# Forgetting attention in pairs of heads, half-width levels and gates moved ahead in linear attention

## The diff under test

The forgetting attention takes two heads in a step (16 steps). Scores of both go into two of three rotating banks, one after the other on the 64-row halves of the same tile. The two halves are transposed one after the other through one bank, and the value matmuls of the two halves alternate; both heads of a pair have their output in one bank. The reciprocal of both sums is one instruction, the convolution's taps are taken 6 per step in place of 2, and the layer norm's stages sit at new step numbers. In the linear attention the level matmuls take only the columns of later halves as moving operand (64 of 128 per chunk) and VectorE's predicated copy writes only those; the masks are packed to half width. The gate's logits are issued after key units 0 and 1 in place of 1 and 2. One unit of the output gate is projected before the first head, and each head's gate work is one unit ahead.

```diff
-FOX_LAG = 2
-FOX_S, FOX_T, FOX_O = (4, 5), 0, (1, 2)
+FOX_S, FOX_T, FOX_O = (4, 5, 2), 0, 1
-OUT_FILL = 28
+OUT_FILL = 17
-TAPS = 2
+TAPS = 6
...
+        FP = [Y[:, 5:8, :], TMP[:, 0:3, :]]
+        FT = [TMP[:, 6:8, :], GT[:, 2:4, :]]
         def fox_steps():
-            return [(h, qt, P * (qt + 1)) for h in range(8) for qt in range(TT)]
+            return [(p, qt, P * (qt + 1)) for p in range(4) for qt in range(TT)]
...
+            def fox_transposes(j, half):
+                if j == 0 and half == 0:
+                    pe.wait_ge(sem("m1_v_read"), nth("m1_v_read", 4))
+                else:
+                    pe.wait_ge(sem("fox_tcopy"), nth("fox_tcopy", 2 * j + half))
+                pe.wait_ge(sem("fox_probs"), nth("fox_probs", 2 * j + half + 1))
+                for kb in range(fox[j][2] // P):
+                    last = nc.tensor.transpose(B[FOX_T][:, kb * P:(kb + 1) * P], FP[half][:, j % 3, kb * P:(kb + 1) * P], IDENT[:])
+                last.then_inc(sem("fox_trans"), 1)
+
+            for i in range(len(fox) + 3):
                 if i < len(fox):
+                    p, qt, kl = fox[i]
...
+                    if i:
+                        pe.wait_ge(sem("fox_exp"), nth("fox_exp", 2 * i - 1))
+                    banks = [B[FOX_S[(2 * i + half) % 3]] for half in range(2)]
+                    for half in range(2):
+                        r = slice(64 * half, 64 * half + 64)
+                        mm(banks[half][:, 0:kl], Q[r, p, qt * P:(qt + 1) * P], K[r, p, 0:kl], start=True, stop=False)
+                    for half in range(2):
+                        mm(banks[half][:, 0:kl], BF[0:72, 3 + 2 * p + half, :], CUM3[:, 0:kl], start=False, stop=False)
+                        mm(banks[half][:, kl - P:kl], BF[:, 0, :], BF[:, 1, :], start=False, stop=True).then_inc(sem("fox_scores"), 1)
+                j = i - 2
+                if 0 <= j < len(fox):
+                    fox_transposes(j, 0)
                 if i >= OUT_FILL:
                     next(out_filler, None)
-                elif i % 4 != 3:
+                else:
                     next(filler, None)
+                if 0 <= j < len(fox):
+                    fox_transposes(j, 1)
+                j = i - 3
...
                     for kb in range(kl // P):
+                        for half in range(2):
+                            h = 2 * p + half
+                            last = mm(B[FOX_O][64 * half:64 * half + 64, qt * P:(qt + 1) * P], V[:, kb, h * 64:(h + 1) * 64],
+                                      FT[half][:, j % 2, kb * P:(kb + 1) * P], start=(kb == 0), stop=(kb == kl // P - 1))
                     last.then_inc(sem("fox_pv"), 1)
...
+                if i < 6:
+                    next(filler, None)
...
-                if j == 1:
+                if j == 0:
                     pe.wait_ge(sem("c_gk_read"), nth("c_gk_read", 1))
                     gate_logits(0)
                     gate_logits(1)
-                if j == 2:
+                if j == 1:
                     gate_logits(2)
                     gate_logits(3)
...
-                    lhs = TMP[:, 2 + (7 * h + l - 1) % 2, cs] if l else K[:, h, cs]
-                    rhs = TMP[:, 2 + (7 * h + l - 1) % 2, cs] if l else Q[:, h, cs]
-                    last = mm(B[m % 2][:, cs], lhs, rhs, start=True, stop=True)
+                    if l == 0:
+                        last = mm(B[m % 2][:, cs], K[:, h, cs], Q[:, h, cs], start=True, stop=True)
+                    else:
+                        s = LEVELS[l - 1]
+                        qk = TMP[:, 2 + (7 * h + l - 1) % 2, cs]
+                        later = qk.rearrange("p (b w) -> p b w", w=2 * s)[:, :, s:2 * s]
+                        last = mm(B[m % 2][:, c * P // 2:(c + 1) * P // 2].rearrange("p (b w) -> p b w", w=s), qk, later, start=True, stop=True)
...
+            fill()
+            fill()
             for h in range(4):
                 fill()
...
+                    s = LEVELS[l - 1]
+                    n = P // (2 * s)
+                    m = GM[:, l, 0:P // 2].rearrange("p (b w) -> p b w", w=s).unsqueeze(1).to_broadcast([P, TT, n, s])
+                    at = TMP[:, 4 + h, :].rearrange("p (c b w) -> p c b w", c=TT, w=2 * s)[:, :, :, s:2 * s]
+                    src = bank[:, 0:S // 2].rearrange("p (c b w) -> p c b w", c=TT, w=s)
                     dve.wait_ge(sem("gla_at"), nth("gla_at", 8 * h + l))
                     done(v.copy_predicated(at, m, src).then_inc(sem("gla_at"), 1), "gla_at")
...
+            read_gate(0)
+            silu_gate(0)
             for h in range(4):
-                read_gate(2 * h)
+                read_gate(2 * h + 1)
...
-                silu_gate(2 * h)
+                silu_gate(2 * h + 1)
...
-                read_gate(2 * h + 1)
-                silu_gate(2 * h + 1)
...
+                if h < 3:
+                    read_gate(2 * h + 2)
...
+                if h < 3:
+                    silu_gate(2 * h + 2)
```

More of the change, by code:

```diff
@@ L73 @@
 COUT_BANKS = (0, 1, 2, 6, 3, 4, 5, 7)
-TAPS = 2
[L75 to L83, removed]
+TAPS = 6
+MK_READ = (2, 5)
+MV_READ = (9, 13)
+LN_SUM = (6, 9)
+LN_STAT = (7, 10)
+LN_XC = 8
+LN_SQ = 8
+LN_RSQRT = 10
+LN_NORM = 11
+LN_AFF = 11
 FAMILIES = {
@@ L110 @@
     "tcopy": [("fox_tcopy", 32), ("mem_tcopy", 16), ("dif_tcopy", 16)],
-    "pv": [("fox_pv", 32), ("mem_pv", 16), ("dif_pv", 16)],
+    "pv": [("fox_pv", 16), ("mem_pv", 16), ("dif_pv", 16)],
     "high": [("u_high", 4), ("mem_high", 4), ("sub_high", 4), ("gla_high", 8)],
@@ L294, in build @@
         CUM = TMP[0:8, 5, :]
-        YTAIL = Yf[:, 2560:2560 + 2 * S].rearrange("p (t n) -> p t n", n=S)
+        YTAIL = Yf[:, 0:2 * S].rearrange("p (t n) -> p t n", n=S)
         GV = MIX[:, 8:16, :].rearrange("p (t a) n -> p t (a n)", a=2)
@@ L531, in mem_projections @@
                             yield
-                    if t == 0:
-                        yield
             def out_first():
@@ L559, in _ @@
             fox = fox_steps()
-            for i in range(len(fox) + FOX_LAG + 1):
-                if i < len(fox):
[L562 to L569, removed]
+            def fox_transposes(j, half):
[7 more added lines that the diff above has]
+                last.then_inc(sem("fox_trans"), 1)
@@ new lines, in _ @@
+            for i in range(len(fox) + 3):
+                if i < len(fox):
+                    p, qt, kl = fox[i]
+                    if i == 1:
+                        pe.wait_ge(sem("m1_v_read"), nth("m1_v_read", 3))
+                    if i:
[10 more added lines that the diff above has]
+                    fox_transposes(j, 0)
@@ L570, in _ @@
                 if i >= OUT_FILL:
                     next(out_filler, None)
-                elif i % 4 != 3:
+                else:
                     next(filler, None)
-                j = i - FOX_LAG - 1
                 if 0 <= j < len(fox):
[L576 to L581, removed]
+                    fox_transposes(j, 1)
@@ L582, in _ @@
+                j = i - 3
+                if 0 <= j < len(fox):
+                    p, qt, kl = fox[j]
+                    if j % 4 == 0 and p:
+                        pe.wait_ge(sem("fox_low"), nth("fox_low", p))
+                    pe.wait_ge(sem("fox_tcopy"), nth("fox_tcopy", 2 * j + 2))
                     for kb in range(kl // P):
-                        last = mm(o, V[:, kb, h * 64:(h + 1) * 64], TMP[:, 6 + j % 2, kb * P:(kb + 1) * P],
-                                  start=(kb == 0), stop=(kb == kl // P - 1))
+                        for half in range(2):
+                            h = 2 * p + half
+                            last = mm(B[FOX_O][64 * half:64 * half + 64, qt * P:(qt + 1) * P], V[:, kb, h * 64:(h + 1) * 64],
+                                      FT[half][:, j % 2, kb * P:(kb + 1) * P], start=(kb == 0), stop=(kb == kl // P - 1))
@@ L928, in fill @@
             def fill():
-                next(gates_filler)
-                next(gates_filler)
+                next(gates_filler, None)
+                next(gates_filler, None)
+            fill()
+            fill()
             for h in range(4):
@@ L1110, in conv_tail @@
             def conv_tail(i):
-                if i in LN_SQ:
-                    for c in LN_SQ[i]:
+                if i == LN_SQ:
+                    for c in range(4):
                         act.wait_ge(sem("ln_xc"), nth("ln_xc", c + 1))
@@ L1133, in fox_out, with fox_tcopy @@
             def fox_out(m):
-                act.wait_ge(sem("fox_pv"), nth("fox_pv", 8 * (m + 1)))
-                nc.scalar.activation(HH[:, 4 + m, :], B[FOX_O[m % 2]][:], ACT.Copy).then_inc(sem("fox_high"), 1)
+                act.wait_ge(sem("fox_pv"), nth("fox_pv", 4 * (m + 1)))
+                nc.scalar.activation(HH[:, 4 + m, :], B[FOX_O][:], ACT.Copy).then_inc(sem("fox_high"), 1)
             fox = fox_steps()
-            for i in range(len(fox) + FOX_LAG):
+            def fox_tcopy(j, half):
+                kl = fox[j][2]
```

(73 more changed lines are left out.)

## What the kernel has to compute

```python
# first block: z = h @ w_in; a gated convolution with layer norm and silu, beside it
def forgetting_attention(q, k, v, log_f):      # 8 heads of 64
    cum = jnp.cumsum(log_f, axis=1).transpose(0, 2, 1)
    ...                                        # per query block of 128, keys up to kl
        logits = q . k * scale + cum[q] - cum[k]
        p = jax.nn.softmax(jnp.where(mask, logits, NEG_INF), axis=-1)
        outs.append(p . v)
# y = concatenate([silu(layer_norm(conv(u))), att]) @ w_out

# last block: gated linear attention, 4 heads, key 128, value 256
log_a = log_sigmoid(gk_low @ w_gk_up + b_gk) / 16
def step(state, inp):                          # chunks
    b = cumsum(gi)
    o_inter = (qi * exp(b)) . state
    attn[i, j] = sum_k qi[i, k] * exp(b[i, k] - b[j, k]) * ki[j, k]   # j <= i
    o_intra = attn . vi
    ...
o = rmsnorm(o, norm_gain) * silu(g_out)
```

## The kernel as it stood

| what | value |
|---|---|
| profiled execution | 1928.3 us, span 1926.5 us, mean granted clock 0.978 |
| TensorE busy, whole span | 1824.4 us, 95% |
| VectorE, ScalarE, GpSimd busy | 57%, 23%, 55% |
| forgetting attention | first score matmul at 144.5 us, last value matmul ends at 267.5 us |
| 150 to 200 us | TensorE 44.78, VectorE 38.11, ScalarE 16.30 us busy, clock 0.93 |
| 225 to 250 us | TensorE 19.74, VectorE 15.25, ScalarE 15.51 us busy, clock 0.86 |
| levels of linear attention | 1359.6 to 1438 us; 1375 to 1400: TensorE 25.00 of 25, VectorE 19.56 |
| just before them, 1350 to 1375 us | TensorE 19.64 of 25 us, clock 0.93 |
| heads of linear attention | 1438 to 1518 us; 1475 to 1500: TensorE 22.25 of 25, VectorE 14.85 |

### Profiler output for the unedited kernel

How to read it: one execution, slowest core, us unless ns; L and a number is a source line. 1 busy time by engine, 2 the same in 40 slices (tenths; PEclk the granted TensorE clock), 3 DMA queues, 4 the chain that set the end, 5 groups by cost and what they waited for, 6 DMA issues and landing times.

```text
span 1926.5 us, 22399 instructions
## 1 busy us (share of the span) xinstructions
PE 1824.4 (95%) x8270; PEld 1463.6 (76%) x8270; DVE 1096.0 (57%) x1209; ACT 447.6 (23%) x889; POOL 1060.5 (55%) x588
## 2 busy tenths in 40 slices
PE   7989898989999997999999999999898999999997
PEld 5866566668888886776888888887787788888885
DVE  7997636583526167427652533585766574425176
ACT  3203533540102023125220111121334321102021
POOL 7543235246666664532666666665243466666662
PEclk9989999989999998999999999999999999999998
DMA  6221112123333332311233333332121223333331
GB/s 213 88 68 53 44 55 66 45 66 99 97 94 94 98 99 77 98 55 44 88 99 98 96 92 96 98 99 79 42 70 62 66 90 97 99 99 97 93 95 44
DMA packets 45181, 161.32 MB, mean 84 GB/s; under 512 B 5152, under 2 KB 5664, under 8 KB 44976
## 3 DMA queue, kind: packets, MB, share of 16 engines
q1 hardware_dynamic: 43776, 157.31, 26.9%
q10 hardware_dynamic: 1328, 2.92, 0.4%
HBM read 158.11 MB, written 2.10 MB: 83 GB/s over the span
## 4 chain that ended last, share of the span: by engine, by line
PE 83%; DVE 12%; ACT 3%; issue 2%; DMA 0%; DVEq 0%; SPq 0%; ACTq 0%
PE bank L335 19%; PE bank L336 19%; PE bank L337 19%; PE bank L370 2%; PE bank L371 2%; PE bank L372 2%; DVE bank L1503 2%; DVE AL L1406 2%; PE bank L903 1%; PE bank L567 1%; PE bank L583 1%; PE bank L880 1%; PE bank L390 1%; PE bank L882 1%; PE bank L881 1%
## 5 line engine op out<-in xcount | busy, mean ns | idle before, releaser
L264 POOL TENSOR_SCALAR WH<-RAW 128x1024 fp32r<-128x1024 f32 x292 | 317.3, 1087 | 808.7 <-PE bank L337 384.6
L269 POOL TENSOR_TENSOR WL<-RAW,WH 128x1024 fp32r<-128x1024 f32 x292 | 743.3, 2545 | 24.4
L335 PE MATMUL bank<-AH,WH 128*128 128x512 f32 x848 | 331.5, 391 | 0.0
L335 PE MATMUL bank<-HH,WH 128*128 128x512 f32 x848 | 331.4, 391 | 0.0
L336 PE MATMUL bank<-HL,WH 128*128 128x512 f32 x848 | 330.1, 389 | 0.0
L337 PE MATMUL bank<-AH,WL 128*128 128x512 f32 x848 | 330.0, 389 | 0.0
L337 PE MATMUL bank<-HH,WL 128*128 128x512 f32 x848 | 330.0, 389 | 0.0
L336 PE MATMUL bank<-AL,WH 128*128 128x512 f32 x848 | 330.0, 389 | 0.0
L1707 DVE TENSOR_TENSOR HL<-TMP,HH 128x512 fp32r<-128x512 f32 x96 | 242.1, 2522 | 4.0 <-ACT HH L1200 0.8
L1195 ACT ACTIVATE TMP<-bank 128x512 f32<-128x512 f32 x96 | 57.3, 596 | 779.2 <-PE bank L337 739.2
L1713 DVE TENSOR_TENSOR Y<-Y,bank 128x512 f32<-128x512 f32 x72 | 49.5, 687 | 309.3 <-PE bank L337 309.3
(11 more groups left out here) (319 smaller groups left out, 2399.3 us busy)
## 6 DMA issues: line engine op xcount, KB each, us to landing
RAW<-wstream SPq DMA_DIRECT2D x292, 512.0 KB, 3.5
X<-xT SPq DMA_DIRECT2D x4, 512.0 KB, 7.2
out<-Y SPq DMA_DIRECT2D x8, 256.0 KB, 2.2
TMP<-memT ACTq DMA_DIRECT2D x1, 1024.0 KB, 7.9
MIX<-bands ACTq DMA_DIRECT2D x1, 768.0 KB, 6.9
BF<-masks ACTq DMA_DIRECT2D x1, 352.0 KB, 3.2
MIX<-pool_w ACTq DMA_DIRECT2D x1, 256.0 KB, 3.2
GM<-gla_masks ACTq DMA_DIRECT2D x1, 128.0 KB, 3.8
```

What stands on the lines that cost most here:

```text
L264: nc.gpsimd.tensor_scalar(WH[:, s, :, :].rearrange("p k n -> p (k n)"), RAW[:, s, :], 1.0, 1.0, ALU.mult, ALU.mult).then_inc(sem("w_high"), 1)
L269: nc.gpsimd.tensor_tensor(WL[:, s, :, :].rearrange("p k n -> p (k n)"), RAW[:, s, :], f32(WH[:, s, :, :].rearrange("p k n -> p (k n)")), A ...
L335: mm(bank, WH[:, slot, k, :], h(k), start=(k == 0), stop=False)
```

## On the chip

The edit saved 1.6% of the run time.

The changed kernel takes 1900.4 us (median of 4 runs, 1898.99 to 1900.87) against 1929.81 us for the kernel before on the same chip: ratio 0.984, 95% interval 0.9807 to 0.9874, about 29 us less. The prediction of 1882 us named a fall of 47.

A forecast was written before the change was run, and what follows sets the result against it. The prediction took TensorE's chain, with its waits for VectorE and ScalarE, as the bound. Its terms, 27 + 7 + 5 + 8 = 47 us saved, gave 1882 us, 1862 to 1907 eight times in ten.

The forecast's parts named there:

- The attention's term: Forgetting attention, two heads per step: the stage falls from 123 to 96 us, 27 us saved.
- the overlap: Forgetting attention: a pair's 64-row score matmuls overlap, four pairs save 12 us of TensorE; value products may give some more.
- the shorter waits: Forgetting attention: 28 us lie where TensorE waits on VectorE and ScalarE; pairs halve the rounds of that latency.
- the single transposition bank: Forgetting attention: with the score bank it serializes both halves, 20 us more, about 1935 us; slower by over 1%: 0.03.
- The levels' term: Linear attention's levels: halved float32 matmuls save at best 12.5 us over 28 steps; weight loads hold some, so 7 us.
- The logits' term: Gate logits one unit earlier: TensorE's wait ahead of the second level, about 4 us, and some cold clock go: 5 us.
- The heads' term: Linear attention's four heads: softplus done a unit ahead, three or four heads times 3 us, less missing filler: 8 us.

## Afterwards

### Why the prediction was right in its direction and high in its size

The forecast was a fall of 47 us to 1882; the kernel fell by 29 to 1900.4. Four terms were added up: 27 us for the attention in pairs, 7 for the half-width levels, 5 for the earlier gate logits, 8 for the gates ahead of the heads. In the two traces they come to 20.5, nothing, 4.0 and 4.2 us, less 1.3 at the end: every miss goes the same way, and none makes up for another.

**The main cause of the measured gain is that neighbouring matmuls on two halves of TensorE's array overlap.** With the pairs alone the kernel took 1908.29 us, 20.6 less than before. With the pairs kept but the halves' products separated by full-array work, it took 1917.13 us: 16.7 of the whole change's 29 us were gone, some 1.8 of them the separating products. Two heads' scores of 384 columns take 0.92 us, as one head's did before, and a pair's sixteen value instructions 1.02 us, as one head's eight did before, against 2.1 when separated. Over the stage TensorE's busy time in score products fell from 27.2 to 13.5 us and in value products from 24.8 to 13.5; with the halves separated it was 26.5 and 25.3. The Trainium skill says in "TensorEngine Tiling (Array Packing)", section Key Properties, that different tiles of the array can load weights and multiply at the same time; the trace agrees, with these numbers.

**The attention's term: the overlap was right, the shorter waits were not.** The prediction took 12 us from the scores' overlap, said that the values' products "may give some more", and filled up to 27 with waits that pairs would halve. The overlap of scores and values together brought TensorE's busy time in the stage from 108.8 to 83.7 us. But its idle time grew from 14.2 to 18.6 us where it was to shrink. The prediction put 28 us of the stage down to places where TensorE waits; its idle time in the stage was 14.2 us in all, and the rest was its own work. With the halves' products separated the idle time was 10.0 us: the pairs did shorten the waits while the work was as long, but beside the shorter work more of them lies bare. In the first five steps VectorE is the chain, with six convolution taps of 0.66 us between the maxima, and the sixth step, with ten heads' scores behind it, begins at 172.10 us, where the eleventh head's scores had begun at 170.97. Later TensorE waits for ScalarE's copy out of the one transposition bank, 9.8 us in four waits, the longest 4.7. With the layer norm's factor moved to PSUM its slow products shrank from 7.67 to 2.47 us and the kernel still took 1901.73 us: the copy stands in ScalarE's order behind the layer norm's gain and softplus. The prediction named the single transposition bank as the way to a slower kernel; it did not turn the sign, and what it costs stays open, as no run gives each half a bank.

**The levels' term failed: halving the moving columns bought nothing.** The step assumed that a float32 product's time follows its moving columns, less something for weight loads: 7 of 12.5 us. A level's step, eight instructions and the projection matmuls up to the next, took 2.26 us before and 2.28 after; with the levels put back to full width the kernel took 1900.69 us, the same. Eight instructions take 0.89 us with 128 moving columns and 0.84 with 64, and the first projection matmul after them then takes the difference. The trace of the kernel before already had the answer: its eight instructions with a single moving column, in the norm sums ahead of the key units, took 0.79 us.

```profile
1325.71 0.79 PE bank L404 x8
```

With 32 of 128 weight columns loaded and the moving columns left, they took 0.56 us: the weight columns count, though 0.07 us per instruction stays. The Trainium skill states in "TensorE: Matmul & The Clock Gate", section LDWEIGHTS (loading the stationary operand), that a load takes as many ns as its columns divided by 1.2; for 128 columns that is about 107 ns, an estimate from that page. The 0.105 us per instruction agree. By the same rule 32 columns would be about 27 ns, an estimate from that page; the 70 ns measured with them are longer, and the measurement decides. VectorE's predicated copy did shrink, from 0.74 to 0.45 us, and its wait for TensorE grew in turn.

**The logits' term gave 4.0 of its 5 us, 1.6 of them with luck.** The issue of the gate logits one key unit earlier was to remove a wait of some 4 us ahead of the second level product and the cold clock behind it, and both went. But VectorE now reads the last key unit's rows behind the fourth cumulative sum, and the first level product waits for them: 3.0 us where it was 1.4, before and after:

```profile
1359.62 1.13 PE L903 MATMUL bank<-MIX 128*128 128x128 f32 x8 [1.44 <-DVE MIX L1427]
```

```profile
1340.40 1.13 PE L912 MATMUL bank<-MIX 128*128 128x128 f32 x8 [3.03 <-DVE MIX L1451]
```

So the stretch gained 2.4 us. The 1.6 us gained in the levels' stretch are its start without the cold clock, as the step shows no change: before, the granted clock was 0.50, which is 1.2 GHz, from 1367.0 to 1369.5 us, and the second level product's eight instructions took 2.08 us, 0.89 in the steps behind it; after, the clock is 1.00 from the start. That is in part luck: behind the same wait of 3.03 us the clock stayed at 1.00 in this trace and in the two with only the attention's halves separated, but fell to 0.50 for 2.5 to 6 us in the three with the levels at full width, with narrow weights and with the norm's factor in PSUM.

**The heads' term: the period was right, half of it by another way, and the ends were left out.** The gates' work, done a unit ahead, was to take the softplus out of a head's chain. A head went from 21.28 to 17.99 us, the 3 us that were forecast. The head's output no longer waits for the softplus, but the copy that starts the next head does (1457.81 to 1459.67 us in the kernel after). TensorE's wait for that copy fell by 1.6 us; the rest is the clock, which the prediction had no term for here. Six instructions behind the copy, before and after, at granted clocks of 0.50 (1.2 GHz) and 1.00 (2.4 GHz):

```profile
1485.79 2.93 PE L947 MATMUL bank<-MIX,TMP 128*128 128x256 f32 x6 [2.75 <-ACT TMP L1363]
```

```profile
1461.48 1.56 PE L963 MATMUL bank<-MIX,TMP 128*128 128x256 f32 x6 [1.12 <-ACT TMP L1386]
```

Summed over two full periods this is 6.5 us, and the last head's end gives 1.5; but the gate unit that was put ahead of the first head lengthens the stretch before it by 3.8 us (25.7 to 29.5). That leaves 4.2 of the 8. The last head then has no projection left to fill its waits; the output projection behind it starts at a granted clock of 0.50, 1.2 GHz, with 0.43 us between its first matmuls in place of 0.23, and 1.3 us of the lead are lost by the end.

### What to carry to other kernels

Two matmuls that use different halves of the array's rows or columns should be issued as neighbours: here that was worth the time of one of the two, and a full-array product between them took it away. Before narrowing a small float32 product, look in the trace for one with the same weights' size and very few moving columns: if it takes as long, fewer moving columns buy nothing. When a stage is made of less work, list the waits that are left by engine order, not by rounds: a copy that stands behind unrelated work on its engine stays as late as that work.

### What the runs showed of the hardware that was not expected

- Value products of the two column halves issued in two runs still overlapped at the seam: after five instructions of the first half the second half's came in between, and sixteen took 1.5 us, between the 1.02 of alternation and the 2.1 of separation.
- Four VectorE products with both operands in SBUF took 7.67 us beside GpSimd's weight split, 2.50 without it, and 2.47 beside it with one operand in PSUM. The Trainium skill says in "SBUF — State Buffer", section SBUF: two separate sides, that VectorE and GpSimd take one pair of ports in turn, each for a whole instruction, which VectorE needs for two SBUF inputs. The three numbers agree.
- With 32 weight columns in place of 128, the step around the products gained only 0.12 of the 0.28 us that the products lost; the full-array matmul ahead of them started 0.33 us before them in place of 0.23.
